# Local attention: two copies change engines at a group's first item; latent attention: the first low part moves to the tenth item

**Profile.** The page is one execution under the profiler, slowest core; times in us unless marked ns, Lnnn a source line. Parts: engine busy times, 40 slices in busy tenths (PEclk is TensorE's granted clock), DMA queues, the critical chain, the costliest instruction groups (busy, mean ns, idle before and its releaser), DMA issues.

```text
span 2041.8 us, 31282 instructions
## 1 busy us (share of the span) xinstructions
PE 2022.4 (99%) x13047; PEld 1720.3 (84%) x13047; DVE 1323.6 (65%) x1784; ACT 911.6 (45%) x1444; POOL 130.2 (6%) x127
## 2 busy tenths in 40 slices
PE   9999999999999999999999999999999999999998
PEld 7888878788888877789999888787788888999987
DVE  6456478845556577667898547786653437898633
ACT  5252245733151436545545437464632247545423
POOL 0110010400010101300000001001000001000001
PEclk9999999999999999999999999999999999999999
DMA  6332322123313311132332233334023323242321
GB/s 196 114 94 62 103 64 86 43 63 102 109 59 88 120 45 63 43 124 83 92 116 83 104 133 106 102 117 131 22 82 103 100 86 114 83 125 83 104 103 62
DMA packets 158832, 189.49 MB, mean 93 GB/s; under 512 B 4386, under 2 KB 148836, under 8 KB 158564
## 3 DMA queue, kind: packets, MB, share of 16 engines
q1 hardware_dynamic: 155092, 176.51, 27.4%
q0 software_dynamic: 3424, 10.90, 1.7%
q10 hardware_dynamic: 176, 0.07, 0.0%
HBM read 182.20 MB, written 7.36 MB: 93 GB/s over the span
## 4 chain that ended last, share of the span: by engine, by line
PE 95%; DVE 3%; ACT 1%; issue 1%; DMA 0%; DVEq 0%; SPq 0%; ACTq 0%
PE PS L1208 27%; PE PS L1210 26%; PE PS L1209 26%; PE PS L1419 4%; PE PS L1371 3%; PE PS L1387 2%; PE PS L1220 1%; PE PS L1216 1%; PE PS L1217 1%; DVE PT L2635 1%; PE PS L1315 1%; PE PS L1582 0%; PE PS L1656 0%; DVE QRS L2706 0%; PE PS L1344 0%
## 5 line engine op out<-in xcount | busy, mean ns | idle before, releaser
L1208 PE MATMUL PS<-UH,WH 128*128 128x512 f32 (+1 forms) x1472 | 533.8, 363 | 0.9 <-DVE UL L3067 0.9
L1210 PE MATMUL PS<-UH,WL 128*128 128x512 f32 (+1 forms) x1472 | 527.4, 358 | 0.0
L1209 PE MATMUL PS<-UL,WH 128*128 128x512 f32 (+1 forms) x1472 | 527.3, 358 | 0.0
L1861 ACT ACTIVATE WH<-WS 128x2048 fp32r<-128x2048 f32 x104 | 199.6, 1919 | 612.5 <-PE PS L1210 588.8
L2481 DVE TENSOR_TENSOR WL<-WS,WH 128x2048 fp32r<-128x2048 f32 x104 | 238.0, 2289 | 257.4 <-ACT WH L1861 257.3
L1208 PEld LDWEIGHTS PS<-UH,WH 128*128 128x128 f32 x1472 | 278.2, 189 | 47.2 <-issue 6.1
L1210 PEld LDWEIGHTS PS<-UH,WL 128*128 128x128 f32 x1472 | 278.2, 189 | 41.1
L1209 PEld LDWEIGHTS PS<-UL,WH 128*128 128x128 f32 x1472 | 278.4, 189 | 38.6
L1419 PE MATMUL PS<-PT,ARENA 128*64 128x128 f32 x1248 | 85.8, 279 | 7.6 <-DVE PT L2635 2.7
L1419 PEld LDWEIGHTS PS<-PT,ARENA 128*64 128x64 f32 x1248 | 67.0, 136 | 22.7 <-DVE PT L2635 13.6
L1208 PE MATMUL PS<-WH,UH 128*128 128x512 f32 (+1 forms) x224 | 84.0, 375 | 0.2 <-issue 0.2
(11 more groups left out here) (393 smaller groups left out, 4070.9 us busy)
## 6 DMA issues: line engine op xcount, KB each, us to landing
WS<-in_w_in SPq DMA_DIRECT2D x50, 1024.0 KB, 5.3
WS<-in_ffn_w SPq DMA_DIRECT2D x46, 1024.0 KB, 5.3
RAW<-in_ffn_w SPq DMA_DIRECT2D x20, 1024.0 KB, 7.9
WS<-in_w_in SPq DMA_DIRECT2D x22, 512.0 KB, 4.4
WS<-in_w_out SPq DMA_DIRECT2D x8, 1024.0 KB, 5.1
WS<-in_w_gate SPq DMA_DIRECT2D x8, 1024.0 KB, 5.4
WS<-in_w_attn_out SPq DMA_DIRECT2D x4, 1024.0 KB, 5.1
WS<-in_w_lru_out SPq DMA_DIRECT2D x4, 1024.0 KB, 5.0
```

The lines of the kernel that those rows point to most:

```text
L1208: nc.tensor.matmul(dst, sh, mh, start=start, stop=False, skip_group_check=True)
L1209: nc.tensor.matmul(dst, sh, ml, start=False, stop=False, skip_group_check=True)
L1210: return nc.tensor.matmul(dst, sl, mh, start=False, stop=stop, skip_group_check=True)
L1861: nc.scalar.activation(WH[:, c % 2, 0:kt * n], staged(c, kt * n), ACT.Copy).then_inc(w_hi, 1)
```

**Timings so far.**

- median of 3 runs: 2043.9 us (2043.89 to 2044.02)
- the profiled execution: 2043.58 us, of which span 2041.8
- TensorE (PE) busy: 2022.4 us, 99%
- VectorE (DVE) busy: 1323.6 us, 65%
- ScalarE (ACT) busy: 911.6 us, 45%
- GpSimd (POOL) busy: 130.2 us, 6%
- granted TensorE clock: 0.999

**Task.**

```python
# latent attention, per block of 128 queries
s = (einsum('bqhd,bkhd->bhqk', qn, k_nope) + einsum('bqhr,bkr->bhqk', qr, k_rope)) * scale
o = einsum('bhqk,bkhd->bqhd', softmax(s), v)
a = o * silu(gate_a)
x = x + concatenate([a, b]) @ w_out[layer]

# local attention: chunks of 64 tokens see themselves and two chunks back; a sink column joins the softmax
sc = einsum('bnqgrd,bnkgd->bngrqk', qc, kband) * HEAD_DIM ** -0.5 + bias
p = softmax(concatenate([sc, sink]))[..., :-1]
o = einsum('bngrqk,bnkgd->bnqgrd', p, vband)
```

**Patch.** Two edits.

1. Local attention, at the first item of groups 1, 2 and 3 (items 4, 8 and 12; `swapped`). VectorE no longer copies bank 4; it does the least scores of head 0 of the next item, copies both results (banks 6 and 7, `both_results`), and then does head 1. ScalarE copies bank 4 and bank 5, and no result. At the last group's end nothing changes.
2. Latent attention, both layers: the low part of group 0 stands behind item 9 instead of item 6.

```diff
--- before.py
+++ after.py
@@ -923,6 +923,10 @@
 
             return pl.acc["item", pl.item_at[name][0] + (3 if h < 6 else 7), 1]
 
+        def swapped(it):
+
+            return it["kind"] == "swa" and it["t"] == 0 and it["j"] > 0
+
         def results_before(n):
 
             if n // NT == 0:
@@ -1970,6 +1974,10 @@
                 if n >= 2:
                     act.wait_ge(pv_done, n - 1)
                 it = pl.items[n]
+                if swapped(it):
+                    act.wait_ge(pt_dve, n)
+                    nc.scalar.activation(used_half(it, PT[:, n % 2, 0:S]), used_half(it, bank(4)), ACT.Copy
+                                         ).then_inc(pt_dve, 1)
                 nc.scalar.activation(used_half(it, PT[:, n % 2, S:]), used_half(it, bank(5)), ACT.Copy
                                      ).then_inc(pt_act, 1)
 
@@ -2022,7 +2030,7 @@
                     turned(n)
                     if mla and pl.items[n]["last"]:
                         sums_wide(pl.items[n])
-                    if n > n0 and pl.items[n - 1]["last"] and not mla:
+                    if n > n0 and pl.items[n - 1]["last"] and not mla and not swapped(pl.items[n]):
                         result(pl.items[n - 1])
                     if more and not mla:
                         exp_of_item(n + 1, (1,))
@@ -2606,10 +2614,10 @@
                 return nc.vector.tensor_tensor_reduce(out=sc, in0=sc, in1=add, scale=-HD_SCALE, scalar=first,
                                                       op0=ALU.add, op1=ALU.min, accum_out=out_)
 
-            def maxima(n):
+            def maxima(n, heads=(0, 1)):
                 it = pl.items[n]
                 kind, t, j = it["kind"], it["t"], it["j"]
-                for b in range(2):
+                for b in heads:
                     ready(("item", n, b))
                     sc = bank(2 * pl.pair["item", n] + b)
                     if kind == "mla":
@@ -2656,6 +2664,14 @@
                 dst = OUN[:, j, 0, :] if it["kind"] == "dil" else OSU[:, 2 * j, :]
                 nc.vector.tensor_copy(dst, bank(6)).then_inc(o_dve, 1)
 
+            def both_results(it):
+
+                j = it["j"]
+                dve.wait_ge(pv_done, it["n"] + 1)
+                nc.vector.tensor_copy(OSU[:, 2 * j, :], bank(6)).then_inc(o_dve, 1)
+                dve.wait_ge(o_act, it["o_act"] - 1)
+                nc.vector.tensor_copy(OSU[:, 2 * j + 1, :], bank(7)).then_inc(o_act, 1)
+
             def lo_of_value(key):
 
                 kind, L, j = key
@@ -2716,6 +2732,11 @@
                     filler()
                 for n in range(n0, n1):
                     it = pl.items[n]
+                    if swapped(it):
+                        maxima(n + 1, (0,))
+                        both_results(pl.items[n - 1])
+                        maxima(n + 1, (1,))
+                        continue
                     if n0 + 1 < n + 1 < n1:
                         maxima(n + 1)
                     turned(n)
@@ -2725,8 +2746,8 @@
                         sums_spread(it)
                     if n > n0 and pl.items[n - 1]["last"]:
                         result(pl.items[n - 1])
-                    if mla and n - n0 in (6, 13, 14):
-                        lo_of_value(("mla", name[1], (6, 13, 14).index(n - n0)))
+                    if mla and n - n0 in (9, 13, 14):
+                        lo_of_value(("mla", name[1], (9, 13, 14).index(n - n0)))
                 result(pl.items[n1 - 1])
                 if mla:
                     lo_of_value(("mla", name[1], HEADS // 2 - 1))
```

**Predicted.** TensorE, busy 99% of the span, was taken to bound the kernel. Local attention 1.7 plus latent attention 4.0 gave 5.7 us more, 2049.6 by the median; range 2047.2 to 2053.4, own range 2048.9 to 2050.4.

**Outcome.** Change in run time: +0.31%.

The changed kernel takes 2050.88 us, median of 8 runs (2049.37 to 2052.38). The kernel before, measured beside it, takes 2043.96 us (8 runs, 2043.86 to 2045.22). The ratio is 1.0031, 95% interval 1.0022 to 1.0039: slower by 0.2 to 0.4%, 6.9 us between the medians. The profiled execution took 2052.06 us with a span of 2050.3, 8.5 us over the one of before.

The account below looks back on a forecast made before the run.

Parts of the forecast that it names:

- the range of 2047.2 to 2053.4: Whole kernel: time range in us, from the local-attention-gains rival to the cast-first rival, given a chance of 0.86.
- the rival's own sum: Latent attention: GpSimd's next cast runs before waiting VectorE, 1.83 us more per layer, 9.4 in all, 2053.3; 9%.
- slower with 0.78: Whole kernel: chance of being slower by more than 0.2%, about 4.1 us; within that 0.20, faster by more 0.02.
- The forecast's own narrower range: Whole kernel: 5.0 to 6.5 us slower, so 2048.9 to 2050.4 us.
- The two terms: Local attention 1.7 us later, and latent attention, both layers together, 4.0 us later.
- The stall at item 9: Latent attention: low part stands until GpSimd's subtraction ends; item 11's transposes 2.19 and 1.83 us late, item 8's gain included.
- The gain at item 8: Latent attention: without the low part at item 6, item 8's maxima start earlier, gaining TensorE 0.53 us per layer.
- The local attention: Three group openings: head 1 queues behind both copies, its exp delays TensorE's transposes; 0.47 to 0.63 us each, 1.7 later.
- The sum: Whole kernel: 1.7 + 4.0 = 5.7 us on the profiled 2043.58, 2049.3; by the median 2049.6.
- Hidden or in proportion: Latent attention, item 9: low part hidden under GpSimd's subtraction (2044.5) or only slowed by sharing (2046.1); 7% and 7%.
- The cast taking its turn before VectorE: Latent attention: GpSimd's queued 1.89 us cast goes before the waiting low part, 1.83 us more per layer, 2053.3; 9%.
- The local attention gaining: Local attention: each opening gains 0.22 us because the last exp isn't what TensorE's transposes wait for, 2047.2; 5%.

Follow-up runs that it names:

- the edit alone: Only the local attention's edit, first low part left behind item 6, against the kernel before: 2045.66 us, ratio 1.0008.
- The filled gap: Low part behind item 9 plus nine idle products before item 11's transposes, local attention as before, against the kernel before: 2048.08 us, ratio 1.0019.

**Why the prediction was right, and where it fell short.**

- **Direction and time.** 2049.6 was forecast, 2050.88 measured, within the range of 2047.2 to 2053.4 (by the rival's own sum its upper end is 2053.3); slower with 0.78. The forecast's own narrower range, 2048.9 to 2050.4, ends 0.5 below the median. The two terms that it adds were right; a third one was missing.
- **The stall at item 9.** Forecast: low parts of 3.9 and 3.6 us, TensorE late by 2.19 and 1.83, idle 2.7 and 2.4. Measured: 3.91 and 3.55, late by 2.2 and 1.8, idle 2.51 and 2.16. The step from a cast of 0.96 us to a subtraction of 4.57 us, which no row of before showed, was the one that carried most, and it holds: the end is 0.54 behind GpSimd's, with 0.53 in the earlier trace rows. The forecast idle times were the lateness plus the gained 0.53, 0.2 too long each: before, the transposes had started 0.17 ahead of the end of the score products (396.80, against 396.56 + 0.41), and idle time counts only from that end.
- **The gain at item 8.** Forecast 0.53 per layer, no wait before its transposes. They start 0.49 earlier, their wait is gone, and the low part behind item 5 or 10 gives 1.0 to 1.2 for both layers.
- **The local attention.** Forecast 1.7 (0.53 to 0.63 per opening), measured 0.54 at the opening shown and 1.6 for the lowest runs of the edit alone (1.35 by the medians). The wait between the two halves of the transposes is 0.59, where 0.7 was forecast. The value products start 0.26 earlier where 0.22 was forecast, since ScalarE's semaphore reaches TensorE in 0.10 and not in 0.15.
- **What was missing: TensorE's clock.** The sum held that afterwards TensorE is the last to be ready, and priced its work at the pace of before. But behind a gap of 2.2 to 2.5 us the granted clock fell to 0.50 for about 3 us in some executions, which cost 1.5 us in layer 0 and 1.3 in layer 1 of the profile. Taken out, the profile's 8.5 us are the forecast's 5.7. How much of the median's 1.3 us over the forecast is the clock is not settled run by run. The mean granted clock of each run is on record: 1.000 in the three lowest (2049.37, 2049.39, 2049.62), 0.998 in the two highest (2052.06, 2052.38), which fits no fall and two. But the run of 2050.89 has 1.000 as well, and one fall, which takes 0.26 + 0.50 + 0.50 + 0.44 = 1.7 us of 2050 from full speed, would leave it at 0.999 at most: it is 1.5 over the lowest without a fall, and the kernel before, too, spreads over 1.4 us. The filled gap puts the clock's share of the median at some 0.9. The page "TensorE: Matmul & The Clock Gate" of the Trainium skill, section "Part 1: The HAM clock gate (the “warmup” mystery)", has the chip fall to half its clock when TensorE has idled. The rows agree on the two levels; but the page's rule wants a longer idle time than these gaps, and here the measurement decides: the clock fell behind, or in, gaps of 2.2 to 2.5 us.
- **The rivals.** Hidden or in proportion (14% together): refuted, by the rows above and by the step from item 9 to item 10. The cast taking its turn before VectorE (9%): refuted, since the low part ends 0.54 behind the subtraction, and the cast is now 2.35 us long instead of 1.89, so it was GpSimd that stood while the waiting low part ran. The local attention gaining (5%): refuted by the edit alone.

**What to carry to other kernels.**

A gap on an engine is only a place for a step if what the step needs is free in it too: before a VectorE instruction with two inputs in SBUF is moved, look at what GpSimd runs at that time, since the step may last as long as the rest of GpSimd's instruction. Two steps that share one engine between two others should be ordered by who waits at their ends: the 0.26 us saved for the value products was worth nothing behind exp that came 0.58 later. And a stall of the bounding engine is to be priced with its clock: here a gap of over 2 us cost nothing extra or 1.3 to 1.6 us, from one layer or execution to the next.

**What the runs showed of the hardware.**

- A VectorE subtraction with both inputs in SBUF stood until GpSimd's instruction was over, whether that was a cast (0.99 us) or a subtraction of 4.57 us (3.91 us), and then ended 0.53 to 0.55 us later. Started 0.11 us before the end of the subtraction it wasn't lengthened at all (0.68, one instance).
- It came before GpSimd's next queued instruction, a cast, which was lengthened from 1.89 to 2.35 us. A cast that started during the low part was lengthened too (2.23); one that started 0.11 us before the low part's end was not (1.89).
- VectorE's copies and maxima out of PSUM kept their lengths (0.68 and 1.29) under the same subtraction.
- Behind gaps of much the same length TensorE's granted clock fell in one layer and not in the other: in one execution it stayed at 1.00 behind 2.49 us and fell to 0.50 behind 2.19. Twice it fell some 1.5 us after TensorE was busy again (gaps of 2.51 and 2.19 us), once before it was (gap of 2.16 us); each time it stayed at 0.50 for some 3 us. What decides between them stays open. Nine idle products in the gap held it at 1.00 in both layers of the profiled execution.
